# A hybrid decoder step on eight cores: keys of the first two heads made together while x lands, more early places for weights, two query units multiplied whole, cached keys gathered later

## What was changed

Seven things change together, all in the front part.

- x comes in five pieces instead of four (two of them eighths), behind the first weight unit rather than ahead of it.
- The keys of heads 0 and 1 are made together: of each quarter of x, first head 0's products of all three kinds, then head 1's.
- The order of units is then keys 0, keys 1, four query units, keys 2, and so on, in place of keys 0, two query units, keys 1, two query units, keys 2.
- The first two query units are not split: TensorE multiplies them in float32, straight from where they landed.
- Units 4 and 5 are put over x's second and third quarters (places X1 and X2), each free once that quarter is split, squared and read; units 6, 7 and 8 take the places of units 0, 1 and 2. Before, unit 4 went over the last quarter (X3), free once all of x is split and squared.
- ScalarE and VectorE do splits and squares in a new order, and the two tables that ScalarE's queue loads (KEEPT, EARLYT) are asked for later; the rotary factors COSR and SINR are made after the first two heads' keys have been scaled.
- The gather of the cached keys into KCT waits for unit 4 to be used, as KCT lies over X1.

```diff
-X_BEFORE = (0, 1, 1, 1)
+
+X_PIECES = ((0, 2), (2, 4), (4, 8), (8, 12), (12, 16))
+X_BEFORE = (1, 1, 2, 2, 2)
...
-Q_BEHIND = 6 * (2,) + 4 * (1,) + (HEADS + 1 - 10) * (0,)
+Q_BEHIND = (0, 4) + 4 * (2,) + 4 * (1,) + (HEADS + 1 - 10) * (0,)
...
+WHOLE = U_Q[:2]
+SPLIT = [u for u in range(U_SV) if u not in WHOLE] + list(range(U_WRET, UNITS))
...
+FIRST_RAW = (1, 2, 3, ZZ0, X1, X2, 1, 2, 3)
...
+    if u in WHOLE:
+        return None
...
-    if u <= U_K[1]:
-        return [1, 2, 3, ZZ0]
+    if u < len(FIRST_RAW):
+        return [FIRST_RAW[u]]
...
-                if u < U_GATE and SLOT[u] == X3:
-                    sp.wait_ge(S["xl_made"], 4)
-                    sp.wait_ge(S["sq_made"], 4)
-                    sp.wait_ge(S["xs_made"], 1)
+                if u < U_GATE and SLOT[u] in (X1, X2, X3):
+                    quarter = 2 + (X1, X2, X3).index(SLOT[u])
+                    sp.wait_ge(S["xl_made"], 4 * quarter)
+                    sp.wait_ge(S["sq_made"], quarter)
+                    sp.wait_ge(S["xs_made"], quarter)
...
-                for c in (c for c in range(4) if X_BEFORE[c] == u):
-                    sp.dma_start(XT[:, 4 * c:4 * c + 4, :], xt[:, 4 * c:4 * c + 4, :]).then_inc(S[f"x_in{c}"], 16)
-                if u == 1:
+                for c in (c for c in range(len(X_PIECES)) if X_BEFORE[c] == u):
+                    part = slice(*X_PIECES[c])
+                    sp.dma_start(XT[:, part, :], xt[:, part, :]).then_inc(S[f"x_in{c}"], 16)
+                if u == 2:
...
+            def first_keys():
+
+                def high_products(j, c):
+                    assert U_K[j] == j
+                    halves = [(PS[:, 2 * ((j + 1) % 2) + half, 0:TH], slice(half * TH, (half + 1) * TH)) for half in range(2)]
+                    wh = high_part(j)
+                    if c == 0:
+                        pe.wait_ge(S["hi_made"], j + 1)
+                    for k in range(4 * c, 4 * c + 4):
+                        if j == 0:
+                            pe.wait_ge(S["xh_made"], k + 1)
+                        for bank, cols in halves:
+                            pe.matmul(bank, wh[:, k * P:(k + 1) * P], XGH[:, k, cols], start=k == 0, stop=False)
+                    for k in range(4 * c, 4 * c + 4):
+                        if j == 0:
+                            pe.wait_ge(S["xl_made"], k + 1)
+                        for bank, cols in halves:
+                            pe.matmul(bank, wh[:, k * P:(k + 1) * P], XGL[:, k, cols], start=False, stop=False)
+
+                def low_products(j, c):
+                    halves = [(PS[:, 2 * ((j + 1) % 2) + half, 0:TH], slice(half * TH, (half + 1) * TH)) for half in range(2)]
+                    wl = LOW[SLOT[j]]
+                    if c == 0:
+                        pe.wait_ge(S["lo_made"], j + 1)
+                    for k in range(4 * c, 4 * c + 4):
+                        for bank, cols in halves:
+                            mm = pe.matmul(bank, wl[:, k * P:(k + 1) * P], XGH[:, k, cols], start=False, stop=k == KT - 1)
+                    return mm
+
+                for c in range(4):
+                    for j in range(2):
+                        high_products(j, c)
+                        mm = low_products(j, c)
+                        if c == 3:
+                            mm.then_inc(S["w_used"], 1)
+                            nu[0] += 1
...
+                    if nu[0] in WHOLE:
+                        pe.wait_ge(S["own_made"], q + 1)
+                        rows(PS[:, 6 + g % 2, :], 4 * q, q == 0, q == 3, lambda k: OWNT[:, k, :])
+                        continue
...
-            for j in range(HEADS):
-                keys(j)
+            first_keys()
+            for j in range(1, HEADS):
+                if j > 1:
+                    keys(j)
                 if j == 1:
+                    queries(2)
...
-                queries(Q_BEHIND[j])
+                queries(Q_BEHIND[j] - 2 * (j == 1))
...
+            high_unit(0)
             act.wait_ge(S["gain_in"], 16)
             high_x(0)
-            high(0)
-            for c in range(1, 4):
-                high_x(c)
-            act.dma_start(KEEPT[:, :], keep_tab).then_inc(S["keep_in"], 16)
-            act.dma_start(EARLYT[:, :], early_tab).then_inc(S["early_in"], 16)
+            high_x(1)
+            square(0)
+            high_unit(1)
+            high_x(2)
+            square(1)
+            high_x(3)
+            high_x(4)
             for c in range(4):
                 act.wait_ge(S["own_made"], c + 1)
                 act.activation(OWNH[:, 4 * c:4 * c + 4, :], OWNT[:, 4 * c:4 * c + 4, :], ACT.Copy).then_inc(S["own_hi"], 1)
-            high(1)
-            square(0)
-            high(2)
-            square(1)
-            high(3)
             square(2)
             square(3)
-            high(4)
-            high(5)
+            act.dma_start(KEEPT[:, :], keep_tab).then_inc(S["keep_in"], 16)
+            high_unit(4)
             act.wait_ge(S["ssq_all"], 1)
             rb = RB[:, :].rearrange("p (a n) -> p a n", a=2)
             act.activation(rb, PS[:, 4:6, 0:TH], ACT.Ln, scale=1.0 / DM, bias=EPS_RMS)
             act.drain()
             act.activation(RB[:, :], RB[:, :], ACT.Exp, scale=-0.5).then_inc(S["r_row"], 1)
-            high(6)
+            act.dma_start(EARLYT[:, :], early_tab).then_inc(S["early_in"], 16)
+            high_unit(5)
+            high_unit(6)
...
-            for c in range(4):
-
-                dve.wait_ge(S["xh_made"], c + 1)
+
+            def low_x(c):
+
                 for k in range(4 * c, 4 * c + 4):
-                    ins = dve.scalar_tensor_tensor(XGL[:, k, :], XT[:, k, :], G[:, k:k + 1], XGH[:, k, :].bitcast(F32),
-                                                   ALU.mult, ALU.subtract)
-                ins.then_inc(S["xl_made"], 1)
-            low(0)
+                    dve.wait_ge(S["xh_made"], k + 1)
+                    dve.scalar_tensor_tensor(XGL[:, k, :], XT[:, k, :], G[:, k:k + 1], XGH[:, k, :].bitcast(F32),
+                                             ALU.mult, ALU.subtract).then_inc(S["xl_made"], 1)
...
+            low_x(0)
+            low_unit(0)
+            low_unit(1)
+            low_x(1)
+            squares(1)
+            low_x(2)
+            low_x(3)
...
+            low_unit(4)
...
+            dve.wait_ge(S["r_row"], 1)
+            dve.wait_ge(S["w_used"], U_Q[1] + 1)
             key_rows(0)
-            low(6)
             key_rows(1)
+            low_unit(5)
+            low_unit(6)
             root_columns()
+            dve.tensor_tensor(COSR[:, :], early("cos"), RB[:, :], ALU.mult)
+            dve.tensor_tensor(SINR[:, :], early("sin"), RB[:, :], ALU.mult)
...
-            pool.wait_ge(S["xl_made"], 4)
+            pool.wait_ge(S["xl_made"], KT)
             pool.wait_ge(S["sq_made"], 4)
-            pool.wait_ge(S["xs_made"], 1)
+            pool.wait_ge(S["w_used"], FIRST_RAW.index(X1) + 1)
...
```

More of the change, by code:

```diff
@@ L88 @@
 G_RG, G_SG, G_GR, G_GS = 0, 2048, 3072, 5120
-SPLIT = list(range(U_SV)) + list(range(U_WRET, UNITS))
-S_GATE = U_GATE
+WHOLE = U_Q[:2]
+SPLIT = [u for u in range(U_SV) if u not in WHOLE] + list(range(U_WRET, UNITS))
+S_GATE = SPLIT.index(U_GATE)
 S_WRET = S_GATE + N_GATE
@@ L196, in build @@
             "state_in", "gn_in", "xo_in", "fg_in", "k_out0", "k_out1", "v_out", "vs_out", "sh_out", "sn_out", "y_out")
-        sem(*[f"x_in{c}" for c in range(4)], *[f"own_in{c}" for c in range(4)], *[f"raw_in{s}" for s in sorted(set(SLOT))],
+        sem(*[f"x_in{c}" for c in range(len(X_PIECES))], *[f"own_in{c}" for c in range(4)], *[f"raw_in{s}" for s in sorted(set(SLOT))],
             *[f"xn_in{c}" for c in range(4)], "own_hi", "own_lo", "hi_made", "lo_made",
@@ L471, in keys @@
                 assert u == U_K[j]
-                wh, wl = high_part(u), LOW[SLOT[u]]
-                pe.wait_ge(S["hi_made"], u + 1)
+                n = SPLIT.index(u)
+                wh, wl = high_part(n), LOW[SLOT[u]]
+                pe.wait_ge(S["hi_made"], n + 1)
                 if j >= 2:
@@ L477, in keys @@
                 for k in range(KT):
-                    if j == 0 and k % 4 == 0:
-                        pe.wait_ge(S["xl_made"], k // 4 + 1)
                     for x in (XGH, XGL):
@@ L482, in keys @@
                             pe.matmul(bank, wh[:, k * P:(k + 1) * P], x[:, k, cols], start=k == 0 and x is XGH, stop=False)
-                pe.wait_ge(S["lo_made"], u + 1)
+                pe.wait_ge(S["lo_made"], n + 1)
                 for k in range(KT):
@@ L775, in _, with high_unit @@
             act.dma_start(SBB[:, :], sb_bias.broadcast_to([P, H])).then_inc(S["bias_in"], 16)
+            def high_unit(u):
+                high(SPLIT.index(u))
             def high(n):
@@ L783, in high @@
                 if u == U_K[9]:
-                    act.wait_ge(S["xl_made"], 4)
-                    act.wait_ge(S["xs_made"], 1)
+                    act.wait_ge(S["xl_made"], KT)
```

(69 more changed lines are left out.)

## The program it belongs to

```python
def project(xn, w_in):
    cuts = [int(c) for c in np.cumsum(SPLITS)[:-1]]
    return jnp.split(xn @ w_in, cuts, axis=-1)

def prompt_layer(x, norm_gain, w_in, ...):
    xn = rmsnorm(x, norm_gain)                       # x: 512 x 2048
    rq, rk, rv, rg, sq, sk, sv, sg, gr, gs = project(xn, w_in)
    q, k, v = ret_qkv(rq, rk, rv, pos)               # 8 heads of 128, rotary
    ... retention in chunks; stick-breaking attention, 8 heads of 128 ...
    h = merge_out(x, o_ret, rg, o_sb, sg, gr, gs, ret_gn_gain, w_ret_proj, w_sb_proj, w_out)
# sample_layer: the same for 8 tokens of each sample, with keys and values of 512 past
# tokens gathered from a paged pool (pool_k[page_table]) and a recurrent state
```

## Where the time went without the edit

| what | value |
|---|---|
| time, median of 3 runs | 788.05 us (787.33 to 788.31) |
| profiled execution, its own time | 790.25 us |
| span of the slowest core in it (core 2) | 788.2 us |
| spans of the eight cores | 774.9 to 788.2 us |
| TensorE matmul (PE) busy | 751.1 us, 95% |
| TensorE weight load (PEld) busy | 570.6 us, 72% |
| VectorE (DVE) busy | 450.5 us, 57% |
| ScalarE (ACT) busy | 347.6 us, 44% |
| GpSimd (POOL) busy | 26.8 us, 3% |

### Profiler output for the unedited kernel

The page is one execution under the profiler, slowest core; times in us unless marked ns, Lnnn a source line. Parts: engine busy times, 40 slices in busy tenths (PEclk is TensorE's granted clock), DMA queues, the critical chain, the costliest instruction groups (busy, mean ns, idle before and its releaser), DMA issues.

```text
span 788.2 us, 10337 instructions; the slowest of 8 cores (774.9 to 788.2 us)
## 1 busy us (share of the span) xinstructions
PE 751.1 (95%) x4392; PEld 570.6 (72%) x4392; DVE 450.5 (57%) x464; ACT 347.6 (44%) x338; POOL 26.8 (3%) x45
## 2 busy tenths in 40 slices
PE   1979999999999999998999999999999999999996
PEld 1768988899999998645577777777986564366653
DVE  2956334433497557777846677655022112699986
ACT  5734333322711223667636888867000000367665
POOL 0320000000100000000020000010000000000000
PEclk9999899999999999998999999999999999999999
DMA  8758545434723144999938776465999769999992
GB/s 269 253 142 289 185 174 174 174 121 167 288 109 108 55 142 151 320 330 338 342 131 296 257 267 215 160 213 215 306 335 336 264 231 294 313 323 337 334 361 107
DMA packets 28329, 185.70 MB, mean 236 GB/s; under 512 B 3452, under 2 KB 4220, under 8 KB 6820
## 3 DMA queue, kind: packets, MB, share of 16 engines
q1 hardware_dynamic: 25228, 176.47, 66.0%
q10 hardware_dynamic: 1872, 4.39, 1.5%
q0 software_dynamic: 1184, 4.20, 1.5%
HBM read 180.85 MB, written 4.19 MB: 235 GB/s over the span
## 4 chain that ended last, share of the span: by engine, by line
PE 76%; DMA 15%; DVE 4%; ACT 3%; SPq 1%; issue 0%; DVEq 0%; ACTq 0%
PE PS L482 15%; DMA RAW<-w_all 15%; PE PS L462 9%; PE PS L458 8%; PE PS L459 8%; PE PS L486 7%; PE PS L720 7%; PE PS L655 6%; PE PS L669 4%; PE PS L445 4%; DVE LOW L1029 3%; ACT HIGH L790 2%; PE PS L514 2%; PE PS L518 1%; PE PS L616 1%; PE PS L675 1%
## 5 line engine op out<-in xcount | busy, mean ns | idle before, releaser
L1029 DVE TENSOR_TENSOR LOW<-RAW,HIGH 128x2048 fp32r<-128x2048 f32 x121 | 274.8, 2289 | 124.8 <-ACT HIGH L790 123.7
L790 ACT ACTIVATE HIGH<-RAW 128x2048 fp32r<-128x2048 f32 x121 | 230.5, 1915 | 165.6 <-DMA RAW<-w_all 101.6
L482 PE MATMUL PS<-XGH,HIGH 128*128 128x260 f32 x544 | 115.3, 294 | 18.0 <-ACT HIGH L790 13.7
L458 PE MATMUL PS<-HIGH,OWNH 128*72 128x512 f32 x288 | 116.3, 404 | 6.8 <-ACT HIGH L790 6.6
L459 PE MATMUL PS<-HIGH,OWNL 128*72 128x512 f32 x288 | 115.6, 401 | 0.0
L482 PE MATMUL PS<-XGL,HIGH 128*128 128x260 f32 x544 | 112.7, 290 | 0.0
L482 PEld LDWEIGHTS PS<-XGH,HIGH 128*128 128x128 f32 x544 | 87.2, 196 | 19.7 <-ACT HIGH L790 14.1
L482 PEld LDWEIGHTS PS<-XGL,HIGH 128*128 128x128 f32 x544 | 87.4, 196 | 0.0
L462 PE MATMUL PS<-LOW,OWNH 128*72 128x512 f32 x288 | 80.9, 403 | 3.4 <-DVE LOW L1029 3.3
L486 PE MATMUL PS<-XGH,LOW 128*128 128x260 f32 x544 | 68.1, 283 | 0.0
L458 PEld LDWEIGHTS PS<-HIGH,OWNH 128*72 128x72 f32 x288 | 41.7, 145 | 35.4 <-issue 10.0
(11 more groups left out here) (197 smaller groups left out, 799.7 us busy)
## 6 DMA issues: line engine op xcount, KB each, us to landing
RAW<-w_all SPq DMA_DIRECT2D x152, 1024.0 KB, 8.0
XT<-xt SPq DMA_DIRECT2D x4, 1040.0 KB, 14.5
XN<-xn SPq DMA_DIRECT2D x4, 1024.0 KB, 9.6
RAW<-w_own SPq DMA_DIRECT2D x3, 1024.0 KB, 12.7
k_new<-KTB ACTq DMA_DIRECT2D x8, 260.0 KB, 6.4
DEC<-decay_tab ACTq DMA_DIRECT2D x1, 1024.0 KB, 8.4
ST<-state SPq DMA_DIRECT2D x1, 1024.0 KB, 12.9
state_new<-ST SPq DMA_DIRECT2D x1, 1024.0 KB, 6.6
```

The lines of the kernel that those rows point to most:

```text
L458: pe.matmul(bank[0:OWN, :], high[:, k0 + j, :], wh[:, cols], start=first and j == 0, stop=False)
L482: pe.matmul(bank, wh[:, k * P:(k + 1) * P], x[:, k, cols], start=k == 0 and x is XGH, stop=False)
L790: act.activation(high_part(n)[:, :], RAW[SLOT[u]][:, :], ACT.Copy).then_inc(S["hi_made"], 1)
L1029: dve.tensor_tensor(LOW[slot][:, :], RAW[slot][:, :], high_part(n)[:, :].bitcast(F32), ALU.subtract)\
```

## On the chip

The changed kernel takes 778.99 us (median; the kernel before, run beside it, 788.18 us). The medians differ by 9.2 us; the prediction said 775 us, 13 us less than before, with a range of 769 to 781 us. Executions and cores that ran at a lower clock are left out of all comparisons here, which leaves a single execution for two of the experiments and six of the eight cores in two of the traces. In the two later rounds of runs the kernel before took 785.85 and 784.9 us, so a time is compared with that of the kernel before that ran beside it.

The account below looks back on a forecast made before the run. TensorE bounds the kernel from the third head's keys on; their start was put at 10 + 34 + 7 = 51 us, 14.8 us earlier, so 788.05 - 14.8 + 1.8 = 775 us, range 769 to 781.

Parts of the forecast that it names:

- what bounds the kernel: From the third head's keys on: TensorE busy almost without gaps, so the change is worth moving their start, 14.8 us earlier.
- The prediction's reason: Stages after the third keys: they wait for places that TensorE frees, so they move with its start; no separate size.
- the price of a whole unit: Two whole query units before the third keys: 7.02 / 4 = 1.75 us each, 1 us cheaper than a split unit.
- the start: TensorE's first product: near 10 us, with weights first and x's first eighth, after idling 13.3 us before.
- the slow beginning and the waits: Before the third keys: 4.5 us for some 48 products at half pace, 2.5 us waiting for squares and later units.
- Everything behind the whole units: Between whole units and third keys: split units 5.5 us, squares and root columns 2, waiting 2.5.
- the wait for later units: Before the third keys: 2.5 us waiting for the chain of squares and the fifth and sixth units.
- The prediction's way to a slower kernel: First two heads' keys: 192 products at half pace cost 18 us, gather 3 us late, about 792 us; slower 0.05.
- where the gain comes from: Front part: the change removes 13.3 us idle before the first product and the weight queue's hold until 46.9 us.
- what was given back: Around the first scores: 1.8 us for the cached keys' gather landing close and a clock dip falling elsewhere.

## Afterwards

### Why the prediction was right in its direction and range, and where its sum missed

**The main cause.** The kernel is 9.2 us faster because TensorE works on two heads' keys, not one, with each quarter of x as it lands, and does all three kinds of their products there. The time before was 788.18 us, after 778.99 us (ratio 0.9866, 0.9838 to 0.9893), and the start of the third head's keys moved by the same 9.2 us, from 63.8 to 54.6 us on average of the cores. With everything of the change kept but the two heads' keys made one after the other, each with its low products last, that start went back to 63.7 us and the ratio to the kernel before to 1.0009 (0.9988 to 1.0029). With the keys' order kept and the new places and the whole units undone, the ratio was 0.9907 (0.9874 to 0.9940), and 0.9990 (0.9975 to 1.0006) when the order was undone as well. The order of the keys' products is thus necessary here, and it needs neither the places nor the whole units beside it. All these kernels keep the new order of loads, squares and units; the keys' order without that wasn't tried. Nor was one head alone with all its kinds of product on each quarter. With the keys one after the other core 2 had split x by 32.5 us and ended both keys at 49.8 us, the changed kernel at 41.1 us. By an estimate from the traces, one head with its kinds of product reordered would have ended them at 45 us at best and near 47 us by the moved low products alone, so by this half to two thirds of the 8.7 us come from the second head.

**How it works.** x takes until about 26 us to land, and is split until 33 us. A single head has 11.6 us of products, and its last ones can't start before the last quarter of x is split. So with one head, its low products last, TensorE waited 18.5 us in all on core 2 and ended it at 38.3 us; the second head then cost its full 11.6 us. With two heads in turn TensorE waited 12.4 us, nearly all of it before the first product, and had both at 41.1 us: most of the second head fell into time that had been idle or slow.

**Right: what bounds the kernel.** The prediction said that TensorE is busy without gaps from the third keys on, so that the change is worth what it moves their start. The mean start and the medians both moved by 9.2 us, so this held, though that they agree to the tenth is chance: with the keys' order put back alone the start moved by 5.2 us and the ratio by 0.0083, 6.5 us. The early start was kept to the end, also where DMA runs at 320 to 340 GB/s. The prediction's reason, that later transfers wait for places that TensorE frees, was not tested apart.

**Wrong: the price of a whole unit.** The prediction took 7.02 us for 16 matmuls as four units, 1.75 us each, and so 1 us cheaper than a split unit. The kernel's text has four products for each unit, but the trace of the changed kernel has 16 matmuls for its two whole units, eight for each. Measured, the two units took 6.87 us, 3.4 us each, against three times 0.92 us for a split one. The two cost 3.4 us more than the sum had, and 1.4 us more than split ones. With all four units split the third keys started at 54.4 us, no later than the 54.6 of the changed kernel, so the whole units gave nothing measurable back either. The Trainium skill ("FP8 and Floating Point Precision", TensorE Precision Notes) says that true FP32 takes four passes through the array. The trace agrees: a product of 512 columns took 6.87 / 8 = 0.86 us whole, four times 0.215, where one of the split form's three took 0.23 us.

**Wrong: the start.** The prediction had the first product near 10 us. It came at 11.6 us on core 2. The first weight unit was split by about 10.4 us, but x's first eighth, behind it in the queue, was ready only at 11.5 us. This is 1.6 us.

**About right: the slow beginning and the waits.** The prediction allowed 4.5 us for some 48 products at half pace. The pace doubled at about 23 us, after some 42 products; 42 times 0.095 us is 4.0 us. But small waits for splits (1.3 us) and slow first products after them made the two keys take 29.6 us from first product to last, where the sum had 23.2 + 4.5: 1.9 us more. Everything behind the whole units took 8.4 us where the sum had 10, as the wait for later units was 0.7 us rather than 2.5: 1.6 us less. Together the start of the third keys on this core came at 56.4 us and not at 51: 3.4 us by the whole units, 1.6 us by the start, 1.9 us by the keys, less 1.6 us behind.

The prediction's way to a slower kernel, half pace for all 192 products of both keys and so 18 us, didn't happen. The pace doubled at about 23 us here and at about 25 us in the kernel before, so it wasn't the work on two heads that raised it. With the keys one after the other it fell back to half from about 28 us, among waits for x's splits; in the changed kernel, with no such waits there, it didn't.

**Wrong: where the gain comes from.** The prediction named two things that the change takes away, the idle time before the first product and a weight queue held until 46.9 us. It didn't name the work on two heads; that stands only in its sum, as two keys of 11.6 us with no wait for x between their products. Yet the first product came only 1.7 us earlier (13.3 and 11.6 us on core 2). And with the early units put back in their old places the queue was still held, until 39.1 us on one core, and ScalarE there still waited 7 us for that unit. But TensorE had the two whole units to do, and the third keys started at 56.4 us instead of 54.6, on four of eight cores only. So the early places are worth 1.8 us of the start. Most of the starving went with the new orders: the squares that free the old place ended at 46.8 us before and end at 38.8 us now, and with the old places, split units and one head at a time TensorE waited at most 0.5 us for a unit, though there its own later keys also gave the units more time.

**Why all the rest together was worth nothing without the keys' order.** With the keys one after the other and all else kept, the starving was gone as well, and yet the kernel was no faster than before. Against the kernel before, on core 2, head 0 was done at 38.3 us instead of 33.9, because x now lands behind two weight units and is split by 32.5 us, not 27.8; and the two query units took 1.4 us more. The first is 4.4 us, the sum 5.8 us. It cancels what was won: a wait of 3.8 us for a unit, and 2.9 us by the half pace of the units behind it (8.4 us for two; granted clock 0.50). So by these rows the new order of loads has a price, and the work on two heads hides it.

**Not needed: what was given back.** The prediction gave back 1.8 us for a late gather of the cached keys and a dip of the clock. Neither was seen. No wait of TensorE names the gather. Behind the third keys the span was even 1.5 us shorter on average (718.4 and 716.9 us); the granted clock of core 2 from 65.6 to 100 us was 0.90 before and 0.95 after, 5% of 34 us, which is as large, but this wasn't tested, and that mean went from 715.4 to 717.6 us in four of the kernels tried. By the start the sum took off 14.8 us where 9.3 came on that core; the 1.8 us that it gave back without need made up for part of it by luck, and so it was 4 us off and not near 6. The time lies within the range, but near its slow end.

### What to carry to other kernels

Where inputs land piece by piece, give the matrix engine work from more than one consumer on each piece: here a single one, gated by the last piece, left the idle time before it unused, whatever was done for the queue behind. Before pricing an instruction from a row, count how many of them the trace has for one call in the program. And a queue that is held is only a cost where the engine that ends last runs out of work: look for that engine's own wait before buying it a way round.

### What the runs showed of the hardware

The granted clock of the windows doesn't show the slow beginning. From 11.6 to about 23 us it stands at 1.00 in every window of the changed kernel on core 2, while products of 260 columns start every 0.216 us, then every 0.120 us. 0.216 us for 260 columns is the lower of the two levels, 1.2 GHz. The Trainium skill ("TensorE: Matmul & The Clock Gate", Wait — 56ns, not 53.3ns?) has matmuls of a cold array start every N / 1.2 GHz. For 260 columns that is 217 ns, an estimate by that page, and the trace agrees with its 0.216 us. So at the start of these kernels the pace is to be read from the distance of matmuls, not from the clock's row.

The lower level can come back later, and there the row does show it. With the keys one after the other, products alternated with waits for x's splits (one of 1.86 us and one of 0.33 us near 26 us), and core 2 had these windows:

```profile
26.00:31.00 5.00, 4.34 (x18) 3.53 (x19) 5.00 (x6) 4.16 (x9) 4.75 (x6) 0.67 1.00 351
31.00:36.00 5.00, 5.00 (x30) 5.00 (x30) 4.90 (x8) 1.21 (x1) 0.20 (x1) 0.65 1.00 328
```

That is 0.67 and 0.65 where the changed kernel, which had no such waits, stood at 1.00. Such a wait alone doesn't do it: in the kernel before TensorE waited 1.3 us for a split at 27.9 us, and the row stayed at 1.00 while its products went on at the higher level.
